# The inverse of a gated DeltaNet chunk in closed form, and sums of squares in two fp32r parts

## The chip, the cores and the metric

One core of a Trainium2 chip runs the whole kernel as one program. The metric is the device time in microseconds; the core has five engines that run their own instruction streams: PE (TensorE, matrix products), DVE (VectorE), ACT (ScalarE), POOL (GpSimd) and SP (SyncE, which here only issues transfers). Semaphores tie the streams together.

## The reference

One inference step of a two-layer trunk on 528 prompt tokens (16 of them meta tokens) and 32 sample tokens. The first layer, the one that the change touches, is a gated DeltaNet mixer:

- u = rms_norm(h) w_in gives q, k, v, a gate z and two scalars per head; q, k and v go through a causal convolution of width 4 and SiLU; q and k are divided by their length over the 128 features of a head (16 key heads, 32 value heads, two value heads to a key head).
- Per head and per chunk of 64 tokens, with G the running sum of log decays and b the write strength: m = strictly lower part of b_i (k_i . k_j) exp(G_i - G_j). The chunk's new values are (I + m)^-1 applied to (b v - b exp(G) k S), where S is the 128 x 128 state carried from chunk to chunk.
- o = q exp(G) S + (q k^T with decay) v_new; S = S exp(G_last) + (k exp(G_last - G))^T v_new; then an RMS norm, the gate SiLU(z), an output projection and the residual.

```python
m = jnp.where(strict, bc[..., :, None] * kk * decay, 0.0)
sol = lax.linalg.triangular_solve(m + eye, rhs, left_side=True, lower=True, unit_diagonal=True)
...
def l2_norm(x):
    xf = x.astype(jnp.float32)
    return xf * lax.rsqrt(jnp.sum(xf * xf, axis=-1, keepdims=True) + EPS)
```

The second layer (forgetting attention over shared keys and values) and the output projections follow; the change leaves them as they are.

## The kernel before, in words

The kernel has five stages: norms and gates; `delta_layer` (the loop over 16 pairs of value heads, one key head each); the first output projection; the attention layer; the last projection. All that changes lies in `delta_layer` and its tables.

**Tiles.** Features lie on the 128 partitions, tokens along the free dimension: 560 tokens as two halves of 280 columns for the weight products, or 640 padded tokens as ten units of 64 (nine prompt chunks, then the sample chunk, unit 9). A pair's two heads lie in partitions 0 to 63 and 64 to 127 of a [128, 10, 64] or a block diagonal [128, 10, 128] tile.

**Weight products.** A pair needs six column tiles of w_in, each over 16 k tiles. They come in twelve sub-tiles of eight k steps (loads on SP into a ring of three, `w_raw`). ACT's split step copies a sub-tile to `w_hi` (type fp32r), DVE's subtracts that from it to `w_lo`, both in rings of two. A k step is six products of 280 columns: (w_hi, x high), (w_hi, x low), (w_lo, x high) for two halves of the tokens, at line 878. So a pair has 96 k steps, numbered 0 to 95 below; the low part of sub-tile n is needed at k step 8n, and its split waits until sub-tile n - 2 is used up.

**The order.** All else is a list of steps with places (`PAIR_PLACES`; another table changes places for the last turn). A step with place 24.02 stands behind k step 23 and ahead of k step 24 on PE; on ACT, DVE and SP, which have no k steps, the places only order the steps among themselves. Every engine runs its part of a step there, in order, and waits for the semaphores that the step needs. One turn of the loop works on two pairs: the front steps (load, split, evac, tap, conv, silu, square, sumsq, root, recip, zevac, fetch) make pair p, the steps behind (tab, kqn, decay, kkq, mput, mget, fsub, xput, xget, inv, spread, knat, vnat, seq1 to seq3, osq, otr, states, put) consume pair p - 1. Turn 0 has front steps only; turn 16 has the last pair's steps behind, beside k steps of the output projection.

**Sums of squares.** `square` (ACT, line 1025) squares 640 columns of keys or queries into `sq`; `sumsq` (PE, line 890) multiplies by a matrix of ones in plain fp32, 320 columns into each of the PSUM banks E[0] and E[1]; `root` (ACT, line 1030) takes the square root back into `sq`, `recip` (DVE, line 1201) the reciprocal into `rqk`. `kqn` (line 1241 ff.) scales keys and queries into `kqk`.

**The inverse.** `kkq` makes m (tile `MT`, block diagonal, lines 898 and 1257). `mput` (line 822) stores it in HBM, `mget` (line 826) loads the eighty 16 x 16 diagonal blocks into one partition each, `fsub` solves these by substitution in 31 small DVE instructions (lines 1282 to 1295), `xput` (832, 833) stores the inverse blocks and their transposes, `xget` (839 to 843) loads them as `TT`, `Tc` and `TTc`. Then two levels of doubling join blocks of 16 to 32 and of 32 to 64, in two batches of five units: `inv1` on PE makes m T (line 920), on DVE masks it to the level's blocks (`Yc`, line 1304), on ACT spreads it to a block diagonal `Y` (line 1073); `inv2` on PE makes the transposed correction from Y (line 934) and, at the first level only, the plain one from TT (line 932); DVE subtracts them from TTc and Tc (lines 1316, 1315). `spread` (ACT, line 1081) puts TTc into the diagonal of TT for `seq2`. At the second level units 8 and 9, of 16 and 32 tokens, are left out.

**The units.** Per unit c: `seq1` multiplies keys and queries by S (lines 948, 949); DVE makes the right side `Rr`; `seq2` multiplies by TT (line 956); ACT copies the result to `vn` (line 1101); `seq3` makes the state's addition and the output (lines 965, 967); DVE adds S (line 1342) and o. `knat` and `vnat` are transposes on PE with evictions on DVE (lines 1275, 1269).

**Banks.** E[0] and E[1] are shared by kkq, knat, vnat, inv, sumsq and otr; a step on PE waits for the step that took the bank's last contents out.

Of the kernel before, what the change touches and what calls it, by code (L numbers as in the profile page):

```python
# [22 lines left out]
P = 128  # L23
# [26 lines left out]
LEVELS = 6  # L50
BASE = 4
# [17 lines left out]
SKEW = 0  # L69
# [7 lines left out]
for _name, _n in (("ident", P), ("ones", P), ("level", 2 * C), ("incl", C), ("strict", C), ("causal", P)):  # L77
    CONST[_name] = (_at, _at + _n)
    _at += _n
# [3 lines left out]
def constants():  # L83
# [11 lines left out]
    put("level", np.concatenate([((j >> l) % 2 == 1) & ((i >> l) == (j >> l) - 1) for l in range(BASE, LEVELS)], 1))  # L95
# [141 lines left out]
def wait(engine, point):  # L237

    if point is not None:
# [5 lines left out]
        "tab": [2.03],  # L245
        "kqn": [2.01],
        "decay": [11.01],
        "load": [2.05, 2.06, 45.01, 51.01, 51.02, 51.03, 64.03, 64.04, 74.02, 74.05, 87.02, 89.01, 92.01, 92.02, 96.07],
        "split": [2.02, 2.04, 12.01, 20.02, 24.03, 27.02, 35.01, 45.02, 57.02, 71.01, 78.02, 84.02, 93.01, 96.04],
        "kkq": [11.02, 12.02, 15.01],  # L250
        "evac": [20.01, 33.01, 53.01, 63.02],
        "mput": [52.02],
        "mget": [56.03],
        "fsub": [26.02, 26.03, 26.04],
        "xput": [66.02],
        "xget": [73.03],
# [3 lines left out]
        "knat": [42.02, 42.03, 61.01],  # L260
        "vnat": [20.04, 23.01, 23.02],
        "tap": [17.01, 17.02, 20.03, 22.01, 33.03, 33.04, 42.01, 43.01, 56.02, 56.05, 56.06, 58.01, 70.01, 73.06, 74.06,
            77.01],
        "conv": [24.01, 54.02, 60.01, 82.03],
        "silu": [24.02, 56.01, 64.02, 83.02],
        "square": [26.01, 73.02],
        "sumsq": [29.01, 77.03],
        "root": [27.01, 80.01],
        "recip": [29.02, 43.02, 79.02, 91.02],
        "fetch": [33.02],  # L270
# [3 lines left out]
        "square_o": [63.01, 73.01, 74.01, 74.04, 81.01, 81.02, 85.02, 85.03, 95.01, 95.02],  # L274
        "osq": [77.04, 89.02, 95.03],
        "zevac": [87.01, 96.03],
        "otr": [87.03, 96.01, 96.02],
        "states": [96.06],
        "put": [96.05],
# [14 lines left out]
        "inv1": [39.02, 40.01, 43.02, 46.03],  # L294
        "inv2": [41.01, 44.01, 46.02, 64.01],
        "spread": [46.01, 65.01],
# [6 lines left out]
        "square": [75.01, 77.01],  # L303
        "sumsq": [6.04, 56.02],
# [31 lines left out]
def pair_order(places):  # L336

    inverse = [(b, l) for n in range(BASE, LEVELS + SKEW) for b, l in ((0, n), (1, n - SKEW)) if BASE <= l < LEVELS]
# [5 lines left out]
        "conv": tiles, "silu": tiles, "square": qk, "sumsq": qk, "root": qk, "recip": [(t, e) for t in range(2) for e in range(2)],  # L344
        "zevac": [(4,), (5,)], "fetch": once,

        "tab": once, "decay": once, "kqn": once, "kkq": groups, "knat": groups, "vnat": groups, "mput": once, "mget": once, "fsub": [(i,) for i in range(len(FS_PARTS))], "xput": once, "xget": once, "spread": halves, "inv1": inverse,
        "inv2": inverse, "seq1": units, "seq2": units, "seq3": units, "square_o": units, "states": once, "osq": groups,
# [7 lines left out]
def batch(b, l=0):  # L356

    return list(range(5 * b, 5 * b + 5 if (b, l) != (1, LEVELS - 1) else TAIL))

# [292 lines left out]
def delta_layer(nc, top, io, keep, scratch):  # L652

    order, last_order = pair_order(PAIR_PLACES), pair_order({**PAIR_PLACES, **LAST_PAIR_PLACES})
    with ExitStack() as ctx:
# [6 lines left out]
        def signal(name, kind, per=1):  # L662
# [17 lines left out]
        sq = sb("sq2", [P, NPAD])  # L680
        root = sq
# [17 lines left out]
        Yc = sb("Yc", [P, 2, 5, C])  # L699
# [24 lines left out]
        square = signal("square", "square")  # L724
# [15 lines left out]
        mt_sum, y_made, y_spread = signal("mt_sum", "inv1"), signal("y_made", "inv1"), signal("y_spread", "inv1")  # L740
        ty_sum, t_made, tt_spread = signal("ty_sum", "inv2"), signal("t_made", "inv2", 2), signal("tt_spread", "spread")
        m_out, m_in, solved = signal("m_out", "mput", 16), signal("m_in", "mget", 16), Solved(sem("solved"))
        x_out, x_in = signal("x_out", "xput", 32), signal("x_in", "xget", 80)
# [14 lines left out]
                  "inv1": (lambda b, l: True, y_made), "inv2": (lambda b, l: l < LEVELS - 1, t_made), "otr": (lambda g: g % 2 == 0, o_gated),  # L758
                  "sumsq": (lambda t: True, rooted)}),
            Bank({"kkq": (lambda g: g % 2 == 1, kkq_took), "knat": (lambda g: g % 2 == 0, kc_made),  # L760
                  "vnat": (lambda g: g % 2 == 1, bv_made), "inv2": (lambda b, l: True, t_made),
# [22 lines left out]
        def _(sp):  # L784
# [3 lines left out]
            def body(turn):  # L788
                for step in turn.steps():
# [1510 lines left out]
```

## Time and profile before

| | |
|---|---|
| time of the runs shown | 3618.3 us, median of 3 (3613.64 to 3638.72) |
| profiled execution | 3613.48 us; span 3611.7 us, mean granted TensorE clock 0.984 |
| busy share of the span | PE 96%, PEld 93%, DVE 66%, ACT 40% |
| one turn of the pair loop, 309 to 418 us | PE 107.15, DVE 90.32, ACT 50.93 us busy of 109 |
| the pair loop | from about 100 to about 1950 us of the span |

PE is matrix products, PEld the loads of their weights, which overlap. A matrix product's end is modelled, and products run into each other, so a group's busy time says less than the distances between starts. "Idle before" is the time for which an engine stood still ahead of an instruction, with what released it. The granted clock is a share of TensorE's full 2.4 GHz.

### The profile page before, as it was taken

Reading aid. Unit: us, or ns where it says so; the run is one execution under the profiler, and the core shown is the slowest. Engines: PE = TensorE matmul, PEld = TensorE weight load, DVE = VectorE, ACT = ScalarE, POOL = GpSimd, SP = SyncE. Lnnn points to the kernel's source line nnn. Section 1 sums busy time; section 2 is a strip of 40 time slices with the busy share of each in tenths; the row PEclk is TensorE's granted clock in tenths of the full one; section 3 lists DMA queues with packets and bytes.
Section 4 is the critical chain, followed back from the end, with each engine's and each line's share of the span. In section 5 each row is a group of like instructions: output and inputs, shape, how many; then the busy total and the mean of one; then the engine's idle time right before and its main releaser. Section 6 shows DMA issues by size and latency. Waiting matters only on the chain. (4 is left out here: it accounts for less than half of the span.)

```text
span 3611.7 us, 65878 instructions
## 1 busy us (share of the span) xinstructions
PE 3461.8 (96%) x26645; PEld 3350.3 (93%) x26645; DVE 2400.9 (66%) x4566; ACT 1445.9 (40%) x2888; POOL 8.0 (0%) x10
## 2 busy tenths in 40 slices
PE   5899999999999999999978999899999999999799
PEld 3899999999999999999978999799999999999799
DVE  4578888888888878878864322376666666666422
ACT  4344454444454444454433222234444434444322
POOL 0000000000000000000000000000000000000000
PEclk9899999999999999999989999999999999999899
DMA  3344423344423344333354444233343343332443
GB/s 114 97 107 108 107 73 88 91 102 108 102 78 88 91 102 108 94 83 91 87 147 134 153 126 127 76 98 107 94 113 99 86 117 94 105 102 73 145 128 97
DMA packets 699491, 373.80 MB, mean 103 GB/s; under 512 B 125107, under 2 KB 667174, under 8 KB 698630
## 3 DMA queue, kind: packets, MB, share of 16 engines
q1 hardware_dynamic: 604726, 293.09, 31.4%
q10 hardware_dynamic: 94464, 76.50, 6.9%
q8 instruction: 213, 3.49, 0.4%
q14 instruction: 88, 0.72, 0.1%
HBM read 309.39 MB, written 60.14 MB: 102 GB/s over the span
## 5 line engine op out<-in xcount | busy, mean ns | idle before, releaser
L878 PE MATMUL main<-xh,w_hi 128*128 128x280 f32 x3264 | 747.1, 310 | 17.4 <-DVE w_lo L1140 10.7
L878 PE MATMUL main<-xh,w_lo 128*128 128x280 f32 x3264 | 688.0, 292 | 0.0
L878 PE MATMUL main<-xl,w_hi 128*128 128x280 f32 x3264 | 686.5, 292 | 0.0
L878 PEld LDWEIGHTS main<-xh,w_hi 128*128 128x128 f32 x3264 | 511.4, 190 | 22.3 <-DVE w_lo L1140 11.7
L878 PEld LDWEIGHTS main<-xh,w_lo 128*128 128x128 f32 x3264 | 520.8, 189 | 0.0
L878 PEld LDWEIGHTS main<-xl,w_hi 128*128 128x128 f32 x3264 | 518.7, 189 | 0.0
L1897 PE MATMUL b_main<-xh,b_w_hi 128*128 128x272 f32 (+1 forms) x2048 | 454.6, 303 | 0.0
L1897 PE MATMUL b_main<-xh,b_w_lo 128*128 128x272 f32 (+1 forms) x2048 | 426.8, 290 | 0.0
L1897 PE MATMUL b_main<-xl,b_w_hi 128*128 128x272 f32 (+1 forms) x2048 | 426.3, 289 | 0.0
L1897 PEld LDWEIGHTS b_main<-xh,b_w_hi 128*128 128x128 f32 x2048 | 322.8, 189 | 6.5
L1897 PEld LDWEIGHTS b_main<-xh,b_w_lo 128*128 128x128 f32 x2048 | 323.7, 188 | 0.0
L1897 PEld LDWEIGHTS b_main<-xl,b_w_hi 128*128 128x128 f32 x2048 | 322.7, 188 | 0.0
L990 ACT ACTIVATE w_hi<-w_raw 128x1024 fp32r<-128x1024 f32 x204 | 215.6, 1057 | 229.2 <-PE main L878 222.3
L1140 DVE TENSOR_TENSOR w_lo<-w_raw,w_hi 128x1024 fp32r<-128x1024 f32 x204 | 248.0, 1216 | 34.3 <-ACT w_hi L990 33.6
L2162 DVE TENSOR_TENSOR b_w_lo<-b_w_raw,b_w_hi 128x1024 fp32r<-128x1024 f32 x128 | 154.7, 1208 | 147.4 <-ACT b_w_hi L2005 147.4
L1571 DVE TENSOR_TENSOR a_w_lo<-a_w_raw,a_w_hi 128x1024 fp32r<-128x1024 f32 x52 | 63.8, 1226 | 225.6 <-ACT a_w_hi L1522 225.6
L2005 ACT ACTIVATE b_w_hi<-b_w_raw 128x1024 fp32r<-128x1024 f32 x128 | 134.6, 1052 | 191.0 <-PE b_main L1897 183.2
L1168 DVE SCALAR_TENSOR_TENSOR y<-xp,cw,y 128x640 f32<-128x640 f32 x192 | 169.1, 881 | 2.9
L2157 DVE TENSOR_TENSOR b_w_raw<-b_w_raw,vec 128x1024 f32<-128x1024 f32 x128 | 152.8, 1216 | 1.1 <-DMA b_w_raw<-in_kv_w 1.1
L1201 DVE RECIPROCAL rqk<-sq 128x320 f32<-128x320 f32 x64 | 137.7, 2151 | 5.0 <-ACT sq L1030 3.5
L1522 ACT ACTIVATE a_w_hi<-a_w_raw 128x1024 fp32r<-128x1024 f32 x52 | 55.1, 1059 | 201.4 <-PE a_main L1505 186.1
L1571 DVE TENSOR_TENSOR y_w_lo<-y_w_raw,y_w_hi 128x1024 fp32r<-128x1024 f32 x32 | 39.2, 1226 | 142.9 <-ACT y_w_hi L1522 142.9
(304 smaller groups left out, 6290.5 us busy)
## 6 DMA issues: line engine op xcount, KB each, us to landing
w_raw<-in_a_w_in SPq DMA_DIRECT2D x192, 512.0 KB, 4.2
b_w_raw<-in_kv_w SPq DMA_DIRECT2D x64, 512.0 KB, 4.1
b_w_raw<-in_b_w_in SPq DMA_DIRECT2D x64, 512.0 KB, 4.2
a_w_raw<-in_a_w_out SPq DMA_DIRECT2D x52, 512.0 KB, 4.0
y_w_raw<-in_b_w_out SPq DMA_DIRECT2D x32, 512.0 KB, 4.1
M<-MT SPq DMA_DIRECT2D x16, 640.0 KB, 3.6
TT<-XT SPq DMA_DIRECT2D x16, 640.0 KB, 4.8
o<-ot ACTq DMA_DIRECT2D x16, 560.0 KB, 3.0
```

What stands on the lines that cost most here:

```text
L878: m = nc.tensor.matmul(main[2 * (t % 2) + h][:, 0:HALF], hi[:, n % SPLIT_RING, k, :], x[:, KSUB * (n % 2) + k, h * HALF:(h + 1) * HALF], s ...
L990: nc.scalar.activation(w_hi[:, n % SPLIT_RING], w_raw[:, n % RAW_RING], ACT.Copy).then_inc(hi_made, 1)
L1140: nc.vector.tensor_tensor(w_lo[:, n % SPLIT_RING], w_raw[:, n % RAW_RING], w_hi[:, n % SPLIT_RING].bitcast(F32), ALU.subtract).then_inc(lo ...
L1168: m = nc.vector.scalar_tensor_tensor(out=y[:], in0=x, scalar=weight, in1=y[:], op0=ALU.mult, op1=ALU.add)
L1201: nc.vector.reciprocal(rqk[:, t, s], root[:, s]).then_inc(inverted.sem, 1)
L1522: nc.scalar.activation(w_hi[:, g % split_ring], w_raw[:, g % raw_ring], ACT.Copy).then_inc(hi_made, 1)
L1571: nc.vector.tensor_tensor(w_lo[:, g % split_ring], w_raw[:, g % raw_ring], w_hi[:, g % split_ring].bitcast(F32), ALU.subtract).then_inc(lo ...
L1897: m = nc.tensor.matmul(main[2 * (t % 2) + e][:, 0:width], hi[:, n % split_ring, k, :], x[:, KSUB * (n % 2) + k, s], start=(n % 2 == 0 and ...
L2005: nc.scalar.activation(w_hi[:, n % split_ring], w_raw[:, n % raw_ring], ACT.Copy).then_inc(hi_made, 1)
L2157: nc.vector.tensor_tensor(w_raw[:, n % raw_ring], w_raw[:, n % raw_ring], vec[:, g0:g0 + KSUB, None].broadcast_to([P, KSUB, P]), ALU.mult) ...
L2162: nc.vector.tensor_tensor(w_lo[:, n % split_ring], w_raw[:, n % raw_ring], w_hi[:, n % split_ring].bitcast(F32), ALU.subtract).then_inc(lo ...
```

## The change

- **Inverse.** With D the inverse of the 16 x 16 diagonal blocks, Z = (blocks of m below the diagonal ones) D. Then (I + m)^-1 = D (I - Z)(I + Z Z), since Z has four block rows. `inv1` makes Z into `Tc`, its own input, with one mask `below`; `inv2` makes the transpose of D (I - Z) in TTc; `inv3` and `inv4` multiply by Z' twice (the copy between them goes to Tc, on ACT) and add. `Yc` and the load of TT go; the two levels' steps become four steps of two batches.
- **xget** loads both halves of X, then both of XT, with a semaphore each: `inv1` waits for X, `inv2` for XT. Its wait for the values of the turn before goes to `spread`.
- **Sums of squares.** `square` writes the squares to `rqk` and copies them to `sq_hi` (fp32r); a new step `sqlo` on DVE subtracts to `sq_lo`; `sumsq` adds four fp32r products (high and rest, two banks); `root` and `recip` work in `rqk`. A tile of ones in fp32r is made once.
- **Places.** All of `PAIR_PLACES` is new; in the last turn's table only the inverse's steps and sqlo.

The order of the steps that the prediction speaks of, before and after, [n] being n k steps between them on PE, inv1(b,l) batch b at level l, seq1.c unit c:

```
PE before: [11] kkq0 [1] kkq1 [3] kkq2 [5] vnat0 [3] vnat1 vnat2 [4] seq1.0 [2] sumsq0 [13] knat0 knat1
  [10] inv1(0,4) [1] inv1(1,4) [1] inv2(0,4) [2] inv1(0,5) [1] inv2(1,4) [2] inv2(0,5) [2] knat2 [1] seq2.0 ...
  seq1.5 sumsq1 seq2.5 [1] seq3.5 [1] seq1.6 [3] seq2.6 seq3.6 seq1.7 [1] seq2.7 [1] seq3.7 [1] seq1.8 ...
PE after:  [10] kkq0 kkq1 [6] kkq2 [4] vnat0 [2] vnat1 [9] sumsq0 [7] vnat2 [1] seq1.0 [5] knat0 [2] knat1
  [2] knat2 [6] inv1.0 [1] inv1.1 inv2.0 [2] inv3.0 [1] inv4.0 [3] seq2.0 [1] seq3.0 inv2.1 [1] seq1.1 inv3.1 ...
  seq1.6 sumsq1 [1] seq2.6 [1] seq3.6 otr0 [2] seq1.7 [1] seq2.7 seq3.7 [1] seq1.8 [3] seq2.8 ...
DVE before: ... vnat1 vnat2 conv0 silu0 split4 fsub split5 seq1.0 recip0 ... otr1 otr2 zevac1 split(next 1) | kqn tab decay kkq0
DVE after:  ... vnat0 vnat1 conv0 silu0 split4 sqlo0 fsub vnat2 split5 seq1.0 ... otr2 split(next 1) zevac1 | kqn tab decay split2 kkq0
SP before: load2 to load5, mput, mget, load6, load7, xput, xget, load8 ...
SP after:  load3 to load5, mput, load6, mget, load7, xput, xget, load8 ...
```

The core of the diff:

```diff
+    put("below", i // B16 < j // B16)
...
-        "inv1": [52.01, 53.02, 56.04, 67.02],
-        "inv2": [54.01, 57.01, 59.01, 71.03],
-        "spread": [57.03, 73.04],
+        "inv1": [54.01, 55.02],
+        "inv2": [55.03, 62.02],
+        "inv3": [57.01, 63.04],
+        "inv4": [58.03, 73.04],
+        "spread": [60.02, 76.02],
...
                     elif what == "xget":
                         wait(sp, x_out.after(turn))
-                        wait(sp, ty_sum.after(turn, 1, LEVELS - 1, ago=1))
+                        wait(sp, far_sum.after(turn, 1, ago=1))
                         wait(sp, tt_spread.after(turn, 1, ago=1))
-                        wait(sp, vn_sum.after(turn, SAMP, ago=1))
-                        sp.dma_start(TT[:], all_units(scratch["XT"])).then_inc(x_in.sem, 16)
-                        for h in range(2):
-                            r = slice(64 * h, 64 * h + 64)
-                            sp.dma_start(Tc[r], half_units(scratch["X"], h)).then_inc(x_in.sem, 16)
-                            sp.dma_start(TTc[r], half_units(scratch["XT"], h)).then_inc(x_in.sem, 16)
+                        for t, name, sig in ((Tc, "X", x_in), (TTc, "XT", xt_in)):
+                            for h in range(2):
+                                sp.dma_start(t[64 * h:64 * h + 64], half_units(scratch[name], h)).then_inc(sig.sem, 16)
...
-                            m = nc.tensor.matmul(E[e][:, 0:NPAD // 2], ones[:, :], sq[:, e * NPAD // 2:(e + 1) * NPAD // 2],
-                                                 start=True, stop=True)
+                        for part in (sq_hi, sq_lo):
+                            for e in range(2):
+                                m = nc.tensor.matmul(E[e][:, 0:NPAD // 2], ones_r[:, :], part[:, e * NPAD // 2:(e + 1) * NPAD // 2],
+                                                     start=part is sq_hi, stop=part is sq_lo)
...
                     elif what == "inv2":
-                        b, l = a
+                        b, = a
                         wait(pe, bank_e[1].free(turn, step))
...
-                        for i, u in enumerate(batch(b, l)):
-                            if l < LEVELS - 1:
-                                nc.tensor.matmul(E[0][:, C * i:C * i + C], TT[:, u, :], Yc[:, b, i, :],
-                                                 start=True, stop=True)
-                            m = nc.tensor.matmul(E[1][:, C * i:C * i + C], Y[:, b, i, :],
-                                                 TTc[:, u, :], start=True, stop=True)
-                        m.then_inc(ty_sum.sem, 1)
+                        wait(pe, z_spread.after(turn, b))
+                        wait(pe, xt_in.after(turn))
+                        for i, u in enumerate(batch(b)):
+                            m = nc.tensor.matmul(E[1][:, C * i:C * i + C], Y[:, b, i, :], TTc[:, u, :], start=True, stop=True)
+                        m.then_inc(near_sum.sem, 1)
+                    elif what == "inv3":
...
+                        for i, u in enumerate(batch(b, far=True)):
+                            m = nc.tensor.matmul(E[0][:, C * i:C * i + C], Y[:, b, i, :], TTc[:, u, :], start=True, stop=True)
+                        m.then_inc(once_sum.sem, 1)
+                    elif what == "inv4":
...
+                        for i, u in enumerate(batch(b, far=True)):
+                            m = nc.tensor.matmul(E[1][:, C * i:C * i + C], Y[:, b, i, :], Tc[:, u, :], start=True, stop=True)
+                        m.then_inc(far_sum.sem, 1)
...
-                        nc.scalar.activation(sq[:], cqk[:, t], ACT.Square).then_inc(square.sem, 1)
+                        nc.scalar.activation(rqk[:, t], cqk[:, t], ACT.Square).then_inc(squared.sem, 1)
+                        wait(act, squared.after(turn, t))
+                        wait(act, sumsq.after(turn, t, back=1) if t else sumsq.after(turn, 1, ago=1))
+                        nc.scalar.activation(sq_hi[:], rqk[:, t], ACT.Copy).then_inc(square_hi.sem, 1)
...
+                    elif what == "sqlo":
+                        t, = a
+                        wait(dve, square_hi.after(turn, t))
+                        nc.vector.tensor_tensor(sq_lo[:], rqk[:, t], sq_hi[:].bitcast(F32), ALU.subtract).then_inc(square_lo.sem, 1)
...
-                        nc.vector.reciprocal(rqk[:, t, s], root[:, s]).then_inc(inverted.sem, 1)
+                        nc.vector.reciprocal(rqk[:, t, s], rqk[:, t, s]).then_inc(inverted.sem, 1)
...
+                    elif what == "inv3":
+                        b, = a
+                        wait(act, once_sum.after(turn, b))
+                        wait(act, z_spread.after(turn, b))
+                        n = len(batch(b, far=True))
+                        nc.scalar.activation(Tc[:, 5 * b:5 * b + n], E[0][:, 0:n * C].rearrange("p (u c) -> p u c", c=C), ACT.Copy
+                                             ).then_inc(once_made.sem, 1)
                     elif what == "spread":
                         b, = a
-                        wait(act, t_made.after(turn, b, LEVELS - 1))
+                        wait(act, t_made.after(turn, b))
+                        wait(act, vn_sum.after(turn, batch(b)[-1], ago=1))
...
+                        mask = const["below"][:, None, :].broadcast_to([P, 5, C])
+                        nc.vector.tensor_tensor(Tc[:, 5 * b:5 * b + 5], E[0][:, 0:5 * C].rearrange("p (u c) -> p u c", c=C), mask, ALU.mult
+                                                ).then_inc(below.sem, 1)
+                    elif what in ("inv2", "inv4"):
...
+                        nc.vector.tensor_tensor(TTc[:, us], TTc[:, us], e, ALU.add if far else ALU.subtract
+                                                ).then_inc((t_made if far else near_made).sem, 1)
```

## Rows read from the trace of the kernel before

**Rows 1.** the page's line of engines: busy us, share of the span, instructions.

```profile
PE 3461.8 (96%) x26645; PEld 3350.3 (93%) x26645; DVE 2400.9 (66%) x4566; ACT 1445.9 (40%) x2888; POOL 8.0 (0%) x10
```

**Rows 2.** a stretch: us, busy us of each engine, granted clock, DMA.

```profile
309.00:418.00 109.00, 107.15 (x849) 105.36 (x848) 90.32 (x194) 50.93 (x115) 0.00 (x0) 1.00 0.38 95
```

**Rows 3.** SP's timeline: start us, us, line, operation.

```profile
328.73 0.38 SPq L839 DMA_DIRECT2D TT<-XT  x1
...
856.51 0.33 SPq L826 DMA_DIRECT2D fsm<-M  x1
...
1743.74 0.38 SPq L839 DMA_DIRECT2D TT<-XT  x1
```

**Rows 4.** PE's waits: us in total, times, longest.

```profile
PE E L898 <- DVE kqk L1243: 12.0, 1, 12.0
...
PE E L920 <- DMA TTc<-XT: 7.8, 10, 1.3
PE F L948 <- DVE S L1342: 7.6, 15, 0.6
...
PE F L965 <- ACT vn L1101: 6.9, 15, 0.5
```

**Rows 5.** PE's timeline at an inverse's second product: start us, us, line.

```profile
886.51 0.41 PE L932 MATMUL E<-Yc,TT 128*128 128x64 f32 x2
...
888.73 0.50 PE L878 MATMUL main<-xh,w_hi 128*128 128x280 f32 x2
```

**Rows 6.** PE's timeline at a sum of squares.

```profile
919.45 0.39 PE L949 MATMUL F<-S,kqk 128*128 128x128 f32 x2
919.67 1.24 PE L890 MATMUL E<-sq,const_all 128*128 128x320 f32 x4
920.75 0.38 PE L956 MATMUL F<-Rr,TT 128*128 128x128 f32 x2
```

**Rows 7.** PE's timeline at k steps 33 and 40.

```profile
866.65 0.42 PE L878 MATMUL main<-xh,w_hi 128*128 128x280 f32 x2
...
872.06 0.42 PE L878 MATMUL main<-xh,w_hi 128*128 128x280 f32 x2
```

**Rows 8.** groups by line, the inverse's products: count, busy us, mean ns, idle before.

```profile
L934 PE MATMUL E<-TTc,Y 128*128 128x64 f32 x576 | 93.9, 272 | 0.0
...
L920 PE MATMUL E<-Tc,MT 128*128 128x64 f32 x576 | 72.5, 271 | 7.9 <-DMA TTc<-XT 7.8
...
L932 PE MATMUL E<-Yc,TT 128*128 128x64 f32 x320 | 62.5, 277 | 0.0
```

**Rows 9.** groups by line, on DVE and ACT.

```profile
L1073 ACT ACTIVATE Y<-Yc 64x320 f32<-64x320 f32 (+1 forms) x128 | 56.6, 442 | 149.2 <-DVE Yc L1304 148.4
...
L1304 DVE TENSOR_TENSOR Yc<-E,const_all 128x320 f32<-128x320 f32 x64 | 29.3, 458 | 52.0 <-PE E L920 51.9
...
L1316 DVE TENSOR_TENSOR TTc<-TTc,E 128x320 f32<-128x320 f32 x64 | 28.7, 449 | 2.3 <-issue 1.8
...
L1025 ACT ACTIVATE sq<-cqk 128x640 f32<-128x640 f32 x32 | 23.2, 726 | 0.5
...
L1226 DVE TENSOR_TENSOR dec<-dec,ptab 128x640 f32<-128x640 f32 x16 | 13.2, 825 | 0.5
```

**Rows 10.** DVE's timeline, one turn.

```profile
841.32 0.82 DVE L1243 SCALAR_TENSOR_TENSOR kqk<-cqk,rqk 128x640 f32<-128x640 f32 x1
...
860.93 0.37 DVE L1282 TENSOR_SCALAR fsx<-fsm 80x256 f32<-80x256 f32 x1
...
868.27 1.21 DVE L1140 TENSOR_TENSOR w_lo<-w_raw,w_hi 128x1024 fp32r<-128x1024 f32 x1
...
888.96 0.49 DVE L1315 TENSOR_TENSOR Tc<-Tc,E 128x320 f32<-128x320 f32 x1 [2.60 <-PE E L934]
```

**Rows 11.** PE's timeline at the first product of keys with keys.

```profile
844.45 1.05 PE L898 MATMUL E<-kqk 128*128 128x128 f32 x8
```

**Rows 12.** DMA issues: KB, us to landing.

```profile
fsm<-M SPq DMA_DIRECT2D x16, 80.0 KB, 2.7
```

More of the change, by code:

```diff
@@ L76 @@
 CONST = {}
-for _name, _n in (("ident", P), ("ones", P), ("level", 2 * C), ("incl", C), ("strict", C), ("causal", P)):
+for _name, _n in (("ident", P), ("ones", P), ("below", C), ("incl", C), ("strict", C), ("causal", P)):
     CONST[_name] = (_at, _at + _n)
@@ L267 @@
[L267 to L270, printed above, removed]
[3 rows of a table removed]
[L274 to L279, printed above, removed]
+        "tab": [2.01],
+        "kqn": [0.01],
+        "decay": [3.01],
+        "load": [0.00, 0.00, 0.00, 40.02, 42.02, 42.03, 58.02, 60.03, 78.01, 78.02, 78.03, 79.03, 93.01, 93.02, 96.01],
@@ new lines @@
+        "knat": [44.02, 46.03, 48.01],
+        "vnat": [20.03, 22.01, 38.03],
+        "tap": [17.01, 17.02, 20.01, 20.02, 40.01, 42.01, 46.01, 46.02, 58.04, 58.05, 61.02, 62.03, 66.01, 68.04, 68.05,
+            74.01],
+        "conv": [22.03, 49.01, 63.03, 81.02],
+        "silu": [31.01, 55.01, 63.05, 84.01],
+        "square": [31.05, 63.01],
+        "sqlo": [31.03, 73.01],
+        "sumsq": [31.04, 79.04],
+        "root": [38.02, 80.01],
+        "recip": [51.01, 55.04, 80.02, 88.02],
@@ L280 @@
+        "fetch": [38.01],
[3 rows of a table added]
+        "square_o": [68.02, 68.03, 70.03, 76.01, 82.01, 82.02, 85.01, 85.02, 91.01, 93.05],
+        "osq": [77.01, 92.01, 93.06],
+        "zevac": [90.01, 96.05],
+        "otr": [81.03, 94.01, 96.02],
+        "states": [96.03],
+        "put": [96.06],
 }
@@ L293 @@
         "xget": [62.01],
[L294 to L296 removed]
+        "inv1": [39.02, 40.01],
+        "inv2": [41.01, 44.01],
+        "inv3": [43.02, 46.03],
+        "inv4": [46.02, 64.01],
+        "spread": [46.04, 65.01],
         "knat": [5.04, 23.05, 27.01],
@@ L927, in body @@
-                        if l == BASE:
-                            wait(pe, x_in.after(turn))
-                            wait(pe, bank_e[0].free(turn, step))
-                        for i, u in enumerate(batch(b, l)):
-                            if l < LEVELS - 1:
-                                nc.tensor.matmul(E[0][:, C * i:C * i + C], TT[:, u, :], Yc[:, b, i, :],
-                                                 start=True, stop=True)
-                            m = nc.tensor.matmul(E[1][:, C * i:C * i + C], Y[:, b, i, :],
-                                                 TTc[:, u, :], start=True, stop=True)
@@ L1114, in body @@
                                              ).then_inc(o_rooted.sem, 1)
+            nc.scalar.activation(ones_r[:], ones[:, :], ACT.Copy)
             state_in = io["state_delta"].rearrange("l b h k v -> k (l b h) v")
@@ L1185, in body @@
                                 wait(dve, kq_made.after(turn))
-                            wait(dve, square.after(turn, t, ago=1))
+                            wait(dve, squared.after(turn, t, ago=1))
                             out, i0, i1 = cqk[:, t], th[:], y[:]
@@ L1296, in body @@
                     elif what == "inv1":
-                        b, l = a
-                        wait(dve, mt_sum.after(turn, b, l))
-                        last = (b, l - 1) if l > BASE else (b, LEVELS - 1)
-                        wait(dve, y_spread.after(turn, *last, ago=0 if l > BASE else 1))
-                        wait(dve, ty_sum.after(turn, *last, ago=0 if l > BASE else 1))
-                        n = len(batch(b, l))
-                        mask = const["level"][:, None, C * (l - BASE):C * (l - BASE) + C].broadcast_to([P, n, C])
@@ L1304, in body @@
-                        nc.vector.tensor_tensor(Yc[:, b, 0:n], E[0][:, 0:n * C].rearrange("p (u c) -> p u c", c=C), mask, ALU.mult
-                                                ).then_inc(y_made.sem, 1)
-                    elif what == "inv2":
-                        b, l = a
-                        wait(dve, ty_sum.after(turn, b, l))
-                        if l > BASE:
-                            wait(dve, t_made.after(turn, b, l - 1))
-                        n = len(batch(b, l))
-                        e = [E[i][:, 0:n * C].rearrange("p (u c) -> p u c", c=C) for i in range(2)]
+                        b, = a
```

109 lines of the change are left out of this document (52 added, 57 removed), and 6 rows, old and new, of the table PAIR_PLACES.

## The prediction

> **What bounds the kernel now.** I read the page first: TensorE (PE) is busy 96% of the span, VectorE (DVE) 66%, ScalarE (ACT) 40% [rows 1]. A busy PE need not be a full one, so I went to stretches. In one turn of the loop over head pairs PE is busy 107.15 of 109 us at a granted clock of 1.00 (2.4 GHz), DVE 90.32, ACT 50.93 [rows 2]. Thirteen turns lie between the first and the last row of [rows 3] that name the transfer into TT: 1415.0 us, 108.85 each, and none stands out. Then PE's waits [rows 4]: what the pair loop waits for regularly is 7.8 us for the inverse's input, 7.6 for the state S, 6.9 for vn, ten to fifteen times each, about 1.5 us per pair; the 12.0 us for kqk came once. So PE's own instructions set the period: a product removed in this loop gives its time back, unless the new order makes PE wait.
>
> **What a product costs.** A mean duration overlaps its neighbours, so I take distances between starts. Ten products of 64 columns (twenty records, two per fp32 product) lead from 886.51 to 888.73: 2.22 us, 0.222 each [rows 5]. One of 128 columns takes 919.45 to 919.67, also 0.22 [rows 6]: a short product isn't paid by its columns. The sum of squares, two fp32 products of 320 columns, leads from 919.67 to 920.75: 1.08 us [rows 6]. Seven k steps of six fp32r products of 280 columns (steps 33 to 39, counted on from the first sum of squares, which stands behind step 28) lead from 866.65 to 872.06: 0.773 per step, 0.129 per product [rows 7].
>
> **The inverse.** The three lines of its products hold 576, 576 and 320 records, 1472 over 16 pairs, or 46 products per pair [rows 8]. The new form has 10 + 10 + 8 + 8 = 36 in as many bursts (eight). Ten go: 2.22 us per pair, 35.5 in all. From the Trainium skill, FP8 and Floating Point Precision, section TensorE Precision Notes: true FP32 takes four passes through the array. Were columns all that is paid, ten products of 4 x 64 columns at the k step's rate would cost about 1.2 us (an estimate), the inverse would give 19 in place of 35.5, and the forecast would be 3574; the trace has 2.22 at the very place, and I take the trace.
>
> **The sums of squares.** Two fp32 products become four fp32r products of 320 columns. No row has this shape: from below it can't be cheaper than 280 columns (4 x 0.129 = 0.52), from above as dear as the fp32 record, 0.27 (4 x 0.27 = 1.08, no saving). The k step is the same type with the weights changed each time, so I scale it: 4 x 0.147 = 0.59. That saves 0.49 per sum, with 32 sums 15.7 us (0 to 18). Together PE loses 51.2 us of work.
>
> **DVE and ACT.** On DVE the masks and subtractions take (29.3 + 28.7)/16 = 3.6 us per pair [rows 9] and the two on Tc 2 x 0.49 [rows 10], 4.6 in all; the new steps take two masks and two subtractions of about 0.49, additions of 0.48 and about 0.35, 2.8, and two square remainders, priced by the 128x640 subtraction at 0.825 [rows 9], 1.65. Within 0.2 of what went. On ACT the spreads were 56.6/16 = 3.5 [rows 9]; now four of about 0.47, two copies out of PSUM (put at 0.4 and 0.3 from these) and two more copies of 640 columns at 0.726 as for the square [rows 9]: 0.5 more on 51 of 109. Both costed at nothing on the path: DVE has 18.7 us free per turn, ACT 58; if that cover is gone it is because an operation stands in a bad place, below.
>
> **The moved transfers.** SP loses one of five issues (TT) and sends both halves of X first; the first product waits only for X and stands two k steps later (54 instead of 52). The 7.8 us go. Memory put, get and X put keep their order except that the get now stands behind weight load 6; what is queued behind it is the block solve.
>
> **The chain of units.** I counted k steps between the products of neighbouring units in both tables. Before, unit 6 runs value product, state product and unit 7's first product with none between: those are the S and vn waits. After, unit 7's value and state products still touch (6.9 stays), but behind the state product there is a k step: about 7 of 7.6 go.
>
> **New hand-overs.** (1) The square's chain gets a copy and a subtraction and stands ahead of the block solve on DVE; behind the solve come now the third v eviction and then the low part of weight sub-tile 5, which k step 40 waits for. Before, that low part ends at 868.27 + 1.21 = 869.48 [rows 10] and k step 40 starts at 872.06 [rows 7]: 2.6 us to spare. After, PE turns the third v group before k step 38; until k step 40 it has two k steps and a unit's first two products, 1.55 + 0.44 = 2.0 us plus some gap, while DVE needs 0.23 to see it (888.73 to 888.96 [rows 5, 10]), about 0.4 for a 256-wide eviction (0.49 for 320) and 1.21: 1.9. So it just fits, if the solve is done by then; I find it some 0.5 us early. (2) kqk: it ends at 841.32 + 0.82 and is used at 844.45 [rows 10, 11], 2.3 us to spare; its use comes one k step earlier and ACT's weight split (1024 columns, about 1.2 from 0.726 for 640 [rows 9]) stands ahead of z's tanh: 0.4 left. (3) The inverse alternates PE, DVE, ACT, PE with one to three k steps or the other batch between; the shortest, one k step for a PSUM copy, fits by 0.1. (4) The spread on ACT gets the wait that the get of X loses, for the values of the turn before, and the squares' copy waits for the sum before it: both events lie most of a turn back, so nothing queued behind them is held. None of the four shows a wait by this count; as each is within 0.5 us I charge 0.4 per pair, 6 us, from bounds of 0 and 2 us per pair (30).
>
> **Sum.** The profiled execution took 3613.5 us: 3613.5 - 51.2 - 7.8 - 7 + 6 = 3553.5. The median of the runs shown is 3618.3, 4.8 above it, so 3558.
>
> **Rivals.** (A, 0.10) A new wait eats part of it: hand-over (1) is late by 1.5 to 2.5 us in 15 turns, and PE stands before k step 40, 22 to 37 us in place of the 6, for 3574 to 3589. For it: the spare time falls from 2.6 to about 0.3. Against: DVE's count closes. (B, 0.05) The block solve becomes the bound: the get of M is asked for at 856.51 [rows 3] and lands 2.7 us later [rows 12], 859.2; the solve starts at 860.93 when DVE reaches it [rows 10]. The get now stands behind a weight load that waits for low part 3. If this brings M in more than about 2.5 us later, everything behind it (v eviction, low part 5, k step 40) slips as much: one us of slip costs 15. At 4 us beyond the spare time the gain is gone; at 7 it is about 3657, slower. Against: the load's condition, low part 3, falls before the get's old time, so the get should slip by one issue, 0.4. (C, 0.05) The fp32r sum doesn't run at the k step's rate. At two records of the fp32 price each, 8 x 0.27 = 2.16 per sum, it is 1.08 dearer than before: 35 us lost in place of 15.7 gained, 3609. Against: the k steps' records are single. (D, 0.03) PE's gaps in the pairs, now longer, bring the granted clock down to 1.2 GHz in stretches; [rows 2] has 1.00 with 1.85 us idle per turn, and I find no longer ones: if a tenth of a turn ran at half clock, 10 us per pair, 3710.
>
> **The numbers.** The forecast, 3542 to 3572, has 0.77. The low end is 51.2 + 22.3 (all three waits gone) + 2.2 (the sums at their upper bound) off 3618.3, about 3542; the high end takes no wait regained and 2 us per pair of new ones: 3618.3 - 51.2 + 30 = 3597, which holds rival A. What a measurement of this kernel can tell from no change is about 1%, 36 us: faster is below 3582. Faster: the forecast and most of A, 0.83; same: the rest of A, most of C, some of B, 0.11; slower: B and D, 0.06.
>
> **What would show it.** Right: the turn at about 105 us in place of 108.85; 1152 records (36 x 2 x 16) on the inverse's products; sums of squares at 0.6 us from start to next start; no wait for the inverse's input; the vn wait near 6.9. Wrong: PE waiting for the low part of the weights at k step 40 or for kqk in every turn (A, B), granted clock under 1.00 in the turns (D), fp32r sums with two records a product or 0.27 us each (C).

## The result, and the profile after

The kernel after takes 3532.7 us (median of 4 runs, 3531.95 to 3533.24) against 3624.8 us for the kernel before on the same chip (4 runs with those shown above): ratio 0.9744, 95% interval 0.9706 to 0.9782. Four repeats beside other experiments gave 0.9787 (0.9771 to 0.9802), 0.9768, 0.9787 and 0.9773: 2.1 to 2.6% faster. The sign was forecast, the size was not: 3532.7 lies 9 us below the low end of the range, 25 below the forecast.

The page's line of engines, after; it answers [rows 1]. PE has 320 instructions fewer, which is ten products of two records in 16 pairs.

```profile
PE 3400.8 (96%) x26325; PEld 3304.7 (94%) x26325; DVE 2409.8 (68%) x4534; ACT 1450.8 (41%) x2889; POOL 8.0 (0%) x10
```

One turn, after, as a stretch (columns as in [rows 2]): the clock stays at 1.00, PE idles 0.58 us in place of 1.85.

```profile
404.00:508.00 104.00, 103.42 (x827) 102.52 (x827) 90.53 (x191) 51.10 (x116) 0.00 (x0) 1.00 0.36 92
```

SP's timeline, the fetch of X in the first, second, fifteenth and last turn; it answers [rows 3].

```profile
217.37 1.52 SPq L843 DMA_DIRECT2D Tc<-X  x2
...
321.97 1.27 SPq L843 DMA_DIRECT2D Tc<-X  x2
...
1675.75 1.27 SPq L843 DMA_DIRECT2D Tc<-X  x2
...
1787.40 1.27 SPq L843 DMA_DIRECT2D Tc<-X  x2
```

From the first to the fifteenth fetch are 14 turns of 104.17 us; before, the same count gives 108.74 (the first fetch stood at 221.39). So the span's 81.7 us (3611.7 to 3530.0) are 64.0 in these turns, 4.0 ahead of the first, 8.0 in the last turn (119.7 to 111.65 us to the next fetch) and 5.7 behind it. The 4.0 ahead are not the change's: in four more traces of the same kernel, and one with a single step moved, the first fetch stands between 216.5 and 221.9.

PE's waits after; they answer [rows 4]. The waits for the inverse's input and for S are gone, vn's is as it was, that for kqk in the last turn fell from 12.0 to 7.2. Very short idle times are not in this list: the second products of units 4, 5 and 7 start 0.2 us late in each turn, just behind the end of `Rr` on DVE, with 0.02 to 0.04 us of idle.

```profile
PE E L899 <- DVE kqk L1268: 7.2, 1, 7.2
PE F L973 <- ACT vn L1121: 6.9, 15, 0.5
```

Groups by line, the inverse's four lines (they answer [rows 8]): 1152 records. Under them PE's timeline at a sum of squares (answers [rows 6]): one record per fp32r product, 889.19 to 889.85, 0.66 us. The other sum of a turn, between k steps, takes 0.58 (832.96 to 833.55).

```profile
L929 PE MATMUL E<-TTc,Y 128*128 128x64 f32 x320 | 40.0, 272 | 0.0
L921 PE MATMUL E<-Tc,MT 128*128 128x64 f32 x320 | 39.4, 270 | 0.0
L943 PE MATMUL E<-Tc,Y 128*128 128x64 f32 x256 | 32.5, 270 | 0.0
L936 PE MATMUL E<-TTc,Y 128*128 128x64 f32 x256 | 32.1, 268 | 0.0
```

```profile
889.19 0.54 PE L891 MATMUL E<-sq_hi,ones_r 128*128 128x320 f32 x2
889.57 0.45 PE L891 MATMUL E<-sq_lo,ones_r 128*128 128x320 f32 x2
889.85 0.42 PE L878 MATMUL main<-xh,w_hi 128*128 128x280 f32 x2
```

### The profile page after: what moved, and what is told of

The parts are those of the page before. It is cut to its first block and busy times, and to the rows that moved or that the text cites. A ratio compares the mean times of both kernels' runs of the same rounds, so it can differ in the third digit from the quotient of the medians.

```text
span 3530.0 us, 65143 instructions
## 1 busy us (share of the span) xinstructions
PE 3400.8 (96%) x26325; PEld 3304.7 (94%) x26325; DVE 2409.8 (68%) x4534; ACT 1450.8 (41%) x2889; POOL 8.0 (0%) x10
## 5 line engine op out<-in xcount | busy, mean ns | idle before, releaser
L1226 DVE RECIPROCAL rqk<-rqk 128x320 f32<-128x320 f32 x64 | 137.5, 2149 | 5.5 <-ACT rqk L1043 4.6
```

What stands on the lines that cost most here:

```text
L1226: nc.vector.reciprocal(rqk[:, t, s], rqk[:, t, s]).then_inc(inverted.sem, 1)
```

## The experiments

Theory 1: PE's order sets the time, so the gain splits into what PE no longer issues (products, sums) and what lies between the starts where it waited, which is more than the idle time noted there. Rivals: the noted idle time is all a wait costs; or the places alone, or the last turn's order, brought the surplus. One change at a time was undone or made alone.

**The parts.** First the new arithmetic with every other step at its old place:

```diff
+        "inv1": [52.01, 53.02], "inv2": [54.01, 57.01], "inv3": [56.04, 67.02], "inv4": [59.01, 71.03],
+        "sqlo": [26.01, 74.05],
         ... all other places as before
```

> The new inverse and the new sums of squares, with every other step at its place of before (the new steps where the second level's and the square's steps stood). Theory 1 (the work removed is worth what the start-to-start distances say, 36 for the inverse and 11 to 16 for the sums; the rest of the 82 us came from the order, waits that cost more than the idle time noted for them): a span near 3560 (3552 to 3568), the S wait before unit 7 still 0.7 us from start to start, the X wait gone or nearly, since X is now fetched first. Theory 2 (the removed products and transfers were worth more than priced, the order little): a span of 3535 to 3545.

3575.2 us, ratio 0.9900 (0.9882 to 0.9918): less than half of the gain, and above the ranges of both theories. Its waits say why (new lines of the list, and the old one for S):

```profile
PE E L921 <- DVE Tc L1325: 13.1, 15, 1.0
...
PE F L956 <- DVE S L1362: 8.3, 19, 0.6
...
PE F L964 <- DVE Rr L1346: 4.8, 15, 0.3
```

The second batch of the inverse waits for its bank, which DVE empties; that is a hand-over of the kind (3) that the prediction charged for, at the old places. Unit 5's second product waits for `Rr`, which is none of its four: a shorter sum of squares stands ahead of it and covers less. The new places keep the first out, and of the second 0.2 us stays. The new inverse alone with its fetch, with plain fp32 sums, at the old places:

```diff
-  sq_hi, sq_lo, sqlo, four fp32r products
+  sq, two fp32 products of 320 columns      (all other places as before)
```

> Only the new inverse, plain fp32 sums of squares, places of before. Theory 1: 2.2 to 2.3 us per turn for the products and up to 0.7 for the X wait, a span near 3568 (3562 to 3575). Theory 2: the inverse alone brings 60 or more, a span under 3552.

3558.8 us, 0.9858 (0.9843 to 0.9873), a span of 3556.3 in the trace: between the two theories, 6 us below the first's range. Then the kernel after with the plain sums put back:

```diff
-  sq_hi, sq_lo, "sqlo": [31.03, 73.01], four fp32r products
+  sq, two fp32 products of 320 columns      (all other places as after)
```

> The changed kernel with plain fp32 sums of squares (squares into a tile of their own, no remainder step), everything else at the new places. Theory 1: the sums are worth 0.67 to 0.98 us per turn, a span of 3541 to 3546. Theory 2 (the sums are worth more than priced, since the chain of the block solve is shorter without them): outside of it; if the remainder step on DVE costs time on the path, a span at or under 3530.

3549.5 us, 0.9831 (0.9816 to 0.9845), a span of 3547.7: 2 us above theory 1's range. Last, the old kernel with the new order of the fetch alone:

```diff
-  TT<-XT, (Tc<-X half, TTc<-XT half) x 2      one semaphore, inv1 waits for all five
+  Tc<-X x 2 | TT<-XT, TTc<-XT x 2             two semaphores, inv1 waits for the first
```

> The kernel before with one thing changed: the fetch of the block inverses brings the two halves of X first, on a semaphore of their own, and TT and the halves of the transpose behind them on a second one, which the second group of products waits for. Old inverse, old sums, old places. Theory 1: the wait on X (7.8 us noted, 10 to 11 us between the starts) goes, with it the turns in which the granted clock falls after a long wait, and so the spread of the runs: about 3603 to 3607, spread under 6 us, against 3608 to 3622 for the kernel before on this chip. Theory 2: the noted 7.8 us and no more, with the spread of before. Rival: the fetch still arrives late for the second group of products, which waits in place of the first: no change.

3600.2 us (10 runs, 3595.7 to 3606.1), 0.9964 (0.9949 to 0.9979): 13 us (8 to 18), nearer to theory 1's 10 to 11 than to theory 2's 7.8, which the interval just holds. The spread is 10 us, not under 6, where 18 runs of the kernel before on that chip spread over 35 (3603.6 to 3638.8). So the changes can be read as a ladder, each step one trace's mean of 14 turns (fifteenth fetch less first, by 14; each trace is one run, that of the fetch alone the shortest of its ten):

| kernel | turn, us | step | forecast per pair |
|---|---|---|---|
| before | 108.74 | | |
| fetch of X first | 108.00 | -0.74 | -0.49 (7.8 / 16) |
| and ten products fewer | 105.73 | -2.27 | -2.22 |
| and the new places | 105.13 | -0.60 | -0.06 (7 - 6 us, by 16) |
| and fp32r sums (after) | 104.17 | -0.96 | -0.98 |

The places' step depends on its neighbour: with the fp32r sums in, the same move of places is worth 43 us (3575.2 to 3532.2 on one chip), without them 9.2.

**What the late X costs.** The kernel with the new inverse alone, with the old fetch put back:

```diff
-  Tc<-X x 2 | TTc<-XT x 2                     two semaphores
+  TT<-XT, (Tc<-X half, TTc<-XT half) x 2      one semaphore, inv1 waits for all five
```

> The kernel with the new inverse alone at the old places (plain sums of squares, 3558.8 when it ran before), with the fetch of the block inverses as it was before the change: TT first, the two halves of X and of its transpose by turns behind it, one semaphore for the five. What it tells apart is how much of the 49.8 us of that kernel belongs to the fetch and how much to the fewer products. Theory 1: the wait for the fetched inverse comes back on the first product with 0.5 us noted per turn and 0.7 us between the starts, which is 10 to 11 us: about 3569; the rest, 39 us, is the products. Theory 2: the noted 7.8 us and no more: about 3566.5. Rival: the fetch had nothing to do with it, since fewer products moved the point at which X is wanted: about 3559, no wait in the trace.

3577.5 us (3567.3 to 3580.2) against 3558.8 (3558.1 to 3560.2) without, on another chip (the kernel after takes 3532.7 and 3532.2 on the two): more than theory 1's 11. In the trace PE waits for X in 8 of 16 turns; behind two of the longest waits its granted clock fell. PE's timeline at one of them, and a table of stretches of it (the third number from the end is the granted clock):

```profile
333.47 0.42 PE L879 MATMUL main<-xh,w_lo 128*128 128x280 f32 x2
335.54 1.47 PE L921 MATMUL E<-Tc,MT 128*128 128x64 f32 x10 [1.66 <-DMA TTc<-XT]
```

```profile
333.00:335.00 2.00, 0.88 (x7) 0.66 (x6) 1.48 (x2) 0.00 (x0) 0.00 (x0) 1.00 1.18 250
335.00:337.00 2.00, 1.46 (x11) 1.49 (x12) 0.00 (x0) 0.00 (x0) 0.00 (x0) 0.88 1.12 272
337.00:339.00 2.00, 2.00 (x11) 2.00 (x11) 0.49 (x1) 1.39 (x4) 0.00 (x0) 0.50 0.86 228
...
345.00:347.00 2.00, 2.00 (x12) 2.00 (x11) 1.86 (x3) 0.00 (x0) 0.00 (x0) 0.56 0.00 0
347.00:349.00 2.00, 2.00 (x20) 2.00 (x18) 0.95 (x2) 0.96 (x2) 0.00 (x0) 1.00 0.00 0
```

Behind 1.66 us of idle PE runs for some 10 us at 0.50, that is at 1.2 GHz, 11 records in 2 us in place of 19 or 20; that turn took 111.5 us, the same turn without the old fetch 106.6. The fourteenth turn has 1.75 us and the same fall. To test whether length does it, the kernel before with its first product one k step earlier, so that it waits longer in every turn:

```diff
-        "inv1": [52.01, 53.02, 56.04, 67.02],
+        "inv1": [51.01, 53.02, 56.04, 67.02],
```

> The kernel before with the first group of products of the inverse one k step earlier (51.01 instead of 52.01), so that it waits about 0.77 us longer for the fetch in every turn; all else as it was. Theory 1: a wait costs its own length, and beyond some 1.6 us, as in two turns of the kernel with the old fetch, TensorE's granted clock falls to 0.5 for about 8.5 us, which costs some 4 us more: 0.77 us in 15 turns is 10 to 12 us, and 4 to 6 turns with the fall 17 to 25 us: 27 to 37 us above the kernel before, with turns in the trace at a granted clock of 0.95. Rival: the fall of the clock has nothing to do with the length of the wait: 10 to 12 us above it, clock 1.00 in every turn.

3629.9 us (3620.4 to 3644.9), ratio 1.0034 (1.0008 to 1.0061), 15.6 us more by the medians, 3 to 22 by the interval: it shuts out theory 1's 27 to 37 and holds the rival's 10 to 12, but the clock was not 1.00 in every turn, as the rival had it. The noted wait rose from 7.8 to 17.7 us, and the clock fell in two turns, behind waits of 1.93 and 2.47 us, but for some 3 us and not 10, and not at all behind one of 1.80:

```profile
449.00:451.00 2.00, 1.02 (x9) 1.05 (x10) 0.40 (x1) 0.00 (x0) 0.00 (x0) 1.00 1.16 289
451.00:453.00 2.00, 2.00 (x13) 2.00 (x13) 0.49 (x1) 1.12 (x3) 0.00 (x0) 0.65 1.08 280
453.00:455.00 2.00, 2.00 (x11) 2.00 (x11) 0.00 (x0) 0.78 (x4) 0.00 (x0) 0.50 0.07 18
455.00:457.00 2.00, 2.00 (x19) 1.96 (x18) 0.49 (x1) 0.92 (x2) 0.00 (x0) 1.00 0.00 0
```

So long waits can bring the clock down, and theory 1's price of 4 us for each was too high here; what makes the fall long or short stays open.

**The states' step.** The last turn gained 8.0 us, more than another turn (4.6), and the forecast has no word on it. The change also moves `states`, which stores S, ahead of the pair's output, and `tab` waits for these stores before it clears S. Put back:

```diff
-        "states": [96.03],
+        "states": [96.07],
```

> The kernel after with the step that stores the states put back behind the step that stores the pair's output (place 96.07 instead of 96.03); nothing else. Theory 1: in the last turn the table step of VectorE stands ahead of the keys and waits for these stores, so the later issue comes back on TensorE: the wait of the products on the keys goes from 7.2 us to about 12, VectorE is idle for about 5 us ahead of the clearing of S, and the time is 4.8 us above the kernel after (about 3537 against 3532); the other 15 turns don't change. Rival: the last turn gained by its order of steps as a whole and the stores have nothing to do with it; then the time is that of the kernel after, within 1 us, and the wait stays near 7 us.

3540.4 us (3537.5 to 3544.5) beside 3532.7 (3529.9 to 3534.3) for the kernel after: 7.7 us, but not where theory 1 had them. The wait for kqk in the last turn went to 8.1, not to 12. What came back is a wait of ACT in 15 turns, in which its step `zs`, a copy of the gate, stands ahead of the decays; the kernel before has it too (82.2 us, 15 times), the kernel after not:

```profile
ACT zs L1059 <- DMA out_delta_s<-S: 66.4, 15, 5.1
```

Behind it the products of keys with keys wait for QK (the decayed products that DVE takes out), 3.3 us in 9 turns, 0.8 after. The turn grew from 104.17 to 104.60 us, so the other turns pay for most of it, some 6 us in 14. kqk's wait is 9.9 to 10.1 in five kernels at old places, those with the old fetch among them, and 6.8 to 7.2 in the others at new ones: the 12.0 belong to the one trace of before. Along the ladder the last turn takes 119.69, 116.74, 114.65, 113.07 and 111.65 us. So 2.95 of its 8.0 us lie between the trace of before and that of the fetch alone, 2.0 of them kqk's; the products gave 2.09, the places 1.58, the sums 1.42.

**Taking the last wait out.** The vn wait of unit 7 is left. A k step between the two products should take it away:

```diff
-        "seq1": [..., 83.01, 85.03, 90.02],
+        "seq1": [..., 83.01, 86.03, 90.02],
-        "seq3": [..., 81.01, 84.03, 89.01, 93.03],
+        "seq3": [..., 81.01, 85.00, 89.01, 93.03],
```

> The kernel after with one k step put between the second and the third product of unit 7 (third product from 84.03 to 85.00, first product of unit 8 from 85.03 to 86.03). It takes away the one wait that TensorE still has in every turn (on the evacuated new values). Theory 1: a wait costs what lies between the starts of the two instructions beyond their own work, 0.73 us per turn, so 15 or 16 turns give 11 us: about 3521. Theory 2: a wait costs the idle time that the trace notes ahead of the waiting instruction, 6.9 us in all: about 3525. Rival: the chain of the units moves back by a k step and unit 8 then waits for S as unit 7 did before: no change, 3532, with a new wait at the first product of unit 8.

3546.7 us, 14 slower than the kernel after. The vn wait went, but the split at 84.04 now stands ahead of the third product, and its subtraction (902.70, 1.23 us) ahead of the update of S on DVE; unit 8 waits for S:

```profile
902.70 1.23 DVE L1161 TENSOR_TENSOR w_lo<-w_raw,w_hi 128x1024 fp32r<-128x1024 f32 x1 [0.23 <-ACT w_hi L998]
903.96 0.42 DVE L1362 TENSOR_TENSOR S<-Sf,F 128x256 f32<-128x256 f32 x1
```

With that split behind it:

```diff
-        "split": [..., 79.01, 84.04, 93.04, 96.04],
+        "split": [..., 79.01, 85.04, 93.04, 96.04],
```

> The kernel of the k step between the second and third product of unit 7 (3546.7), with the one split of weights that stood at 84.04 put at 85.04, behind that third product on VectorE's order. Theory 1: what made that kernel slower than the kernel after was the split's 1.23 us, which had come ahead of the update of S on VectorE's queue when the third product moved behind it; without it S is made 0.5 to 1 us earlier in every turn, the waits of 0.8 and 0.3 us at units 8 and 9 go, no wait on the new values comes back, and the time is 0.73 us per turn under the kernel after: about 3522. Rival: with one k step only between the third product of unit 7 and the first of unit 8 S is late anyway (0.4 us of update behind 0.9 us of products), a wait of some 0.3 us stays at unit 8: between 3530 and 3536.

3555.9 us, slower again: the split had moved past two squares on ACT too, one of which waits for DVE, so its copy came late, the subtraction with it (1.42 us of idle), unit 8's second product waited 1.0 us for Rr, which stands behind, and unit 9's first 0.8 us for S. So both queues were kept as in the kernel after (the split straight behind the third product and ahead of the squares), and in a second kernel the last reciprocal was moved as well:

```diff
-        "split": [..., 79.01, 85.04, 93.04, 96.04],
+        "split": [..., 79.01, 85.005, 93.04, 96.04],
-        "recip": [51.01, 55.04, 80.02, 88.02],     second kernel only
+        "recip": [51.01, 55.04, 80.02, 90.03],
```

> The kernel after with one k step between the second and third product of unit 7 and one between that and the first product of unit 8, as before (3546.7), but with the split put straight behind the third product, so that the orders of VectorE and ScalarE stay exactly those of the kernel after. Theory 1 (worth by the starts, 0.73 us per turn): unit 8's chain of Rr, reciprocal and S is set by VectorE and keeps its times, so unit 9's first product, which had 0.2 us to spare in the kernel after, waits some 0.5 us for S: net 0 to -4 us, 3529 to 3534. Theory 2 (worth by the noted idle, 0.46 us): the same chain leaves nothing or a loss, 3533 to 3540. Rival: another wait of 1 us as in the two kernels before it: over 3545.

> The same, and the last reciprocal of the norms (2.15 us of VectorE) from 88.02 to 90.03, that is from ahead of unit 8's update of S to behind unit 9's Rr and oq. Theory 1: unit 8's S is then 2 us early, no wait is left in the unit chain, and the time is 0.7 us per turn under the kernel after: 3520 to 3525. Theory 2: 0.46 us per turn: 3525 to 3528. Rival: the reciprocal comes too late for the keys at the start of the next turn, or holds unit 9's S and the stores back: a wait of the products on the keys, 3535 or more.

3531.6 and 3535.3 us, beside 3533.7 for the kernel after on that chip: neither gains. A wait turned up elsewhere, in the first (PE's timeline) at unit 9's first product, in the second (PE's waits) at the transposes of the output:

```profile
901.92 0.42 PE L878 MATMUL main<-xh,w_lo 128*128 128x280 f32 x2
902.89 0.46 PE L956 MATMUL F<-S,kqk 128*128 128x128 f32 x2 [0.55 <-DVE S L1362]
```

```profile
PE E L981 <- DVE on L1376: 8.0, 15, 0.5
```

By the starts, summed over 14 turns, unit 7's wait cost 0.74 us per turn, S's in the first kernel 0.73, the transposes' in the second 0.96. The first came out as theory 1 had it, in the place of the wait and in the time, though its 2 us below the base are within the runs' spread. The second has the time of its rival, not the place. In these two the wait only moved; that the chain through DVE sets the end at this place fits, but no run took that chain out. No version beat the kernel after.

**The base.** The kernel after, unchanged, beside each group of the above:

> The changed kernel itself, as the base for the others on the same chip. Both theories: a span of 3530 to 3532 us, the time 1.5 to 2.5 us above it; before at 3612 to 3630.

> The kernel after, unchanged, as the base for the other three on the same chip: 3532 us, 0.978 of the kernel before.

> The kernel after, unchanged, as the base for the first on the same chip: 3532 us.

> The kernel after, unchanged, as the base for the two others on the same chip: 3533 us.

3532.2, 3532.7, 3534.4 and 3533.7 us.

## Why the prediction was wrong in size

The mechanism held: work taken off a full TensorE came back as time. What failed is a step of the sum, the hand-overs set against the S wait, with the price of the waits behind it.

- **What bounds the kernel, and the products: right.** 1152 records, 2.27 us per turn for ten products fewer where 2.22 was forecast. The estimate by columns from the Trainium skill (FP8 and Floating Point Precision, TensorE Precision Notes), about 1.2 us, would have missed by half; the measurement decides for the price by product.
- **Sums of squares: right, at the new places.** 0.58 and 0.66 us from start to next start against 0.59 taken. The 1.08 taken off holds for both sums of a turn: the one of [rows 6], and the one ahead of a k step, 862.48 to 863.32 in the same trace, where 0.84 to the next start is followed by 0.37 in place of 0.13 for the k step's first product. 0.96 per turn, 17.4 us by the medians of one chip against 15.7. At the old places the same sums cost 16.5 us (3558.8 to 3575.2): DVE's new work at "nothing on the path" rests on the places.
- **New hand-overs with the S wait: the step that failed.** The S wait's 7 us were all but cancelled by "0.4 per pair, 6 us" for waits that no count showed. Measured, the new places gave 0.60 us per turn, not 0.06. The S wait alone was worth more than noted: in the two rows of before, the product of 0.22 us should have let the next start at 927.54; it started 0.66 later (the mean of 14 turns is 0.67), with 0.50 noted. None of the four hand-overs shows a wait: in the turn of the two rows of after, the third v eviction and the low part of sub-tile 5 on DVE end at 840.92, and k step 40, which waits for the low part ahead of its first product, begins at 841.15, 0.23 us later; kqk was ready 0.9 us ahead of its use. One hand-over that is not among the four did cost: unit 5's second product, which the old order had behind a sum of squares, now starts 0.2 us late. And the move of `states`, of which the prediction says nothing, is inside the 0.60: without it the places would have given some 0.17 (an estimate: 0.60 less the 0.43 by which the turn grew when it was put back, with the fp32r sums in). The 0.54 per turn is 8.6 us in 16 pairs.

```profile
927.32 0.39 PE L967 MATMUL F<-vn,QK 128*128 128x128 f32 x2
928.20 0.49 PE L948 MATMUL F<-S,kqk 128*128 128x128 f32 x2 [0.50 <-DVE S L1342]
```

```profile
839.36 0.43 DVE L1294 TENSOR_TENSOR bv<-E,ptab 128x256 f32<-128x256 f32 x1 [0.88 <-PE E L914]
839.70 1.22 DVE L1161 TENSOR_TENSOR w_lo<-w_raw,w_hi 128x1024 fp32r<-128x1024 f32 x1
```

- **Waits priced by the noted idle time: too small.** In the rows of 901.92 and 902.89 two products of 280 columns (0.26 us by [rows 7]) should have let the next start at 902.18; it started 0.71 later, with 0.55 noted. At the vn wait the mean is 0.74 for 0.46 noted. A product's modelled end hides the first 0.15 to 0.3 us. X's wait was 7.8 as noted and 9.7 by the starts of the same trace; it also differs from run to run, and 13 (8 to 18) were measured. By the ladder it is 0.25 per turn more than forecast, 4.0 us.
- **The base and the range.** The profiled execution's distance to the median, 4.8 us, was added to the forecast; for the kernel after it is 0.8. That spread goes with the late X: 35 us before, 10 with the fetch alone changed, 8 for the kernel after (20 runs, 3529.9 to 3537.8). And 8.6 us came outside of the 14 turns, beyond two turns' worth: 4.0 ahead of the first fetch, the rest in the last turn and behind it, where the one trace of before was long, 2.0 us of kqk's wait among it. So of the 25 us 8.6 are the failed step, 4.0 X, 4.0 the base and 8.6 the ends. The low end had the waits at 22.3 us, about what X and the places gave (1.34 per turn, 21.4 in 16); it stood 9 us too high for the base and the ends, which is as much chance of one trace as a fault of the mechanism.
- **Rivals.** A (k step 40 late): no such wait. B (M late): the get landed in 4.1 us where it took 2.7 [rows 12], but the solve was done before DVE stood idle for 0.88 us ahead of the v eviction above. C: one record per product, 0.145 to 0.165 us each. D: the clock is 1.00 in the turn above; in the loop's full turns it fell only in kernels with the old fetch.

DMA issues after (KB, us from issue to landing); before, X's two halves took 5.9 behind TT's 640 KB:

```profile
Tc<-X SPq DMA_DIRECT2D x32, 160.0 KB, 3.5
...
fsm<-M SPq DMA_DIRECT2D x16, 80.0 KB, 4.1
```

## What to carry to other kernels

Price a wait on a full TensorE by the distance between the starts around it less the work between, not by the idle time noted, and if the kernel's runs spread, look for a transfer that lands just too late before adding that spread to a forecast. Hand-overs that a count showed to fit cost nothing here, and one that nobody had counted cost 0.2 us per turn: put the doubt in the range, not into a flat charge. A step moved in a written order moves on every engine that runs a part of it: compare the queue of each one, because a small operation that slipped ahead of the chain cost more here (14 and 22 us) than the wait that it was moved for (some 11).

## What the runs showed of the hardware

- Ten fp32 products of 64 columns took 2.22 us from start to next start [rows 5], and 2.27 us per turn went with ten of them: 0.22 to 0.23 each, as for one of 128 columns [rows 6]. A fp32r product of 320 columns took 0.165 behind fp32 products and 0.145 between k steps, against 0.27 for a fp32 record of the same shape, of which there are two per product.
- The granted clock fell to 1.2 GHz behind single waits of TensorE of 1.66, 1.75, 1.93 and 2.47 us in a loop that is otherwise full, for some 10 us in two cases and some 3 us in the two others, and not behind one of 1.80. That the wide spread of the kernel before has this cause no trace shows: its one trace has the clock at 1.00 in all 14 turns. The runs speak for it. In the 18 on one chip the mean granted clock goes down as the time goes up, from 0.986 at 3603.6 us to 0.977 at 3638.8, and 0.009 of 3620 us is about 33 us, nearly the whole spread (an estimate). With the fetch alone changed it lies between 0.986 and 0.983 in ten runs.
